# Conv stage: order of sigmoids, shifted copies, depthwise taps and weight remainders changed on ScalarE and VectorE

### Which function is being tuned?

```python
def _conv_module(h, w1, b1, w_dw, b_dw, ln_g, ln_b, w2, b2):
    z = h @ w1 + b1                       # 1024 -> 2048
    a, g = jnp.split(z, 2, axis=-1)
    z = a * jax.nn.sigmoid(g)             # gate
    zp = jnp.pad(z, ((0, 0), (CONV_WIDTH - 1, 0), (0, 0)))   # width 31
    z = lax.conv_general_dilated(zp, w_dw[:, None, :], window_strides=(1,), padding='VALID',
        dimension_numbers=('NWC', 'WIO', 'NWC'), feature_group_count=D_CONV) + b_dw
    z = jax.nn.silu(_layernorm(z, ln_g, ln_b))
    return z @ w2 + b2                    # "projection" below
# then x = x + conv, RMSNorm, SwiGLU FFN, final RMSNorm
```

### Which lines change?

ScalarE: three of the eight `add_b2` come behind the first sigmoid; `sigmoid(2)` to `sigmoid(4)` come one step earlier among the halves of `stack`; the `high` of projection units 3, 4 and 5 move (3 ahead of `sigmoid(6)`, 4 and 5 in between the SiLUs); the copy to `x_tok` comes behind the last SiLU. VectorE: fewer taps of tile 2 ahead of `glu(3)`, more of tile 6 ahead of `glu(7)`; `low` of unit 0 moves from behind the taps of tile 2 to behind those of tile 4, `low` of unit 1 in among the statistics, and `low` of units 2 to 7 in among the splits of the SiLU's results. No operation is added or left out. TensorE's list and the loads' order stay.

```diff
--- before.py
+++ after.py
@@ -1119,42 +1119,44 @@
                 se.wait_ge(taps_done, i + 1)
                 se.activation(y_mm[:, i, :], ps[:, 5 + i % 2, 0:OWN], ACT.Identity, bias=gain("c_bdw", MM_TILES[i])).then_inc(y_copied, 1)
 
-            for n in range(NT):
+            for n in range(5):
                 add_b2(n)
             sigmoid(0)
+            for n in range(5, NT):
+                add_b2(n)
             sigmoid(1)
+            sigmoid(2)
             stack(1, 0)
-            sigmoid(2)
+            sigmoid(3)
             stack(1, 1)
             high(PROJ_UNIT)
-            sigmoid(3)
+            sigmoid(4)
+            stack(2, 0)
             high(PROJ_UNIT + 1)
-            stack(2, 0)
-            sigmoid(4)
+            sigmoid(5)
             stack(2, 1)
+            copy_y(0)
             high(PROJ_UNIT + 2)
-            sigmoid(5)
+            high(PROJ_UNIT + 3)
+            sigmoid(6)
             stack(3, 0)
-            copy_y(0)
-            sigmoid(6)
             stack(3, 1)
             copy_y(1)
-            high(PROJ_UNIT + 3)
             sigmoid(7)
             stack(4, 0)
             copy_y(2)
+            copy_y(3)
             se.activation(small[:, 62:63], eps, ACT.Sqrt)
-            copy_y(3)
             copy_y(4)
-            high(PROJ_UNIT + 4)
             se.wait_ge(y_moments, 1)
             se.activation(small[:, 58:59], small[:, 57:58], ACT.Sqrt, bias=eps).then_inc(ln2_root, 1)
             se.activation(small[:, 63:64], eps, ACT.Silu)
-            high(PROJ_UNIT + 5)
             for n in range(NT):
                 se.wait_ge(s_turned, n // 3 + 1)
                 se.activation(s_all[:, n, :], s_turn(n), ACT.Silu, scale=gain("c_ln_g", n), bias=gain("c_ln_b", n)).then_inc(s_silu, 1)
-                if n == 3:
+                if n in (2, 4):
+                    high(PROJ_UNIT + 3 + n // 2)
+                if n == NT - 1:
                     se.wait_ge(x_turned, 1)
                     se.activation(x_tok[:, :], ps[:, 2:4, :].rearrange("p a n -> p (a n)"), ACT.Copy).then_inc(x_tok_ready, 1)
 
@@ -1536,24 +1538,23 @@
             stack(0, 1)
             glu(1)
             glu(2)
-            taps(0, 0, 18)
+            taps(0, 0, 15)
             glu(3)
-            taps(0, 18, CONV_W)
-            low(PROJ_UNIT)
+            taps(0, 15, CONV_W)
             glu(4)
             taps(1, 0, 16)
             glu(5)
             taps(1, 16, CONV_W)
-            low(PROJ_UNIT + 1)
-            low(PROJ_UNIT + 2)
+            low(PROJ_UNIT)
             glu(6)
-            taps(2, 0, 20)
+            taps(2, 0, 22)
             glu(7)
             stack(4, 1)
-            taps(2, 20, CONV_W)
-            low(PROJ_UNIT + 3)
-            for g in range(3):
-                stats(g)
+            taps(2, 22, CONV_W)
+            stats(0)
+            low(PROJ_UNIT + 1)
+            stats(1)
+            stats(2)
             ve.wait_ge(y_stats, NT)
             ve.bn_aggr(small[:, 56:58], ln_sums[:, :]).then_inc(y_moments, 1)
             ve.wait_ge(ln2_root, 1)
@@ -1568,8 +1569,8 @@
                 ve.tensor_copy(s_hi[:, n, :], s_all[:, n, :]).then_inc(s_hi_ready, 1)
                 ve.wait_ge(s_hi_ready, n + 1)
                 ve.tensor_tensor(s_lo[:, n, :], s_all[:, n, :], s_hi[:, n, :].bitcast(F32), ALU.subtract).then_inc(s_ready, 1)
-            for j in range(4, NT):
-                low(PROJ_UNIT + j)
+                if n >= 2:
+                    low(PROJ_UNIT + n)
             low(FFN_UNIT[1])
             ve.wait_ge(x_tok_ready, 1)
 
```

### Where does the old version spend its time?

The page is one execution under the profiler, slowest core; times in us unless marked ns, Lnnn a source line. Parts: engine busy times, 40 slices in busy tenths (PEclk is TensorE's granted clock), DMA queues, the critical chain, the costliest instruction groups (busy, mean ns, idle before and its releaser), DMA issues.

```text
span 470.5 us, 7765 instructions; the slowest of 8 cores (466.8 to 470.5 us)
## 1 busy us (share of the span) xinstructions
PE 443.9 (94%) x3068; PEld 366.7 (78%) x3068; DVE 328.0 (70%) x560; ACT 276.6 (59%) x425; POOL 13.7 (3%) x16
## 2 busy tenths in 40 slices
PE   4999999999989999999999999999779799999995
PEld 4889888888868967677787766998757578889883
DVE  1988356034562886977679661769977969998992
ACT  3941250133347667766467643588676699878972
POOL 1720000000000000000000000000000000000000
PEclk9999999999999999999999999999988899999998
DMA  7999992043200877878389999875543899989921
GB/s 208 333 246 318 320 338 79 0 148 123 89 1 2 256 236 266 262 251 252 111 251 322 346 299 331 269 265 180 202 157 125 267 312 311 335 290 320 355 100 45
DMA packets 19923, 104.94 MB, mean 223 GB/s; under 512 B 2352, under 2 KB 5296, under 8 KB 8752
## 3 DMA queue, kind: packets, MB, share of 16 engines
q1 hardware_dynamic: 19744, 104.28, 67.5%
q10 hardware_dynamic: 144, 0.18, 0.3%
HBM read 103.93 MB, written 0.52 MB: 222 GB/s over the span
## 4 chain that ended last, share of the span: by engine, by line
PE 78%; DVE 11%; ACT 5%; POOL 2%; DMA 2%; issue 1%; SPq 0%; ACTq 0%; DVEq 0%; POOLq 0%
PE ps L665 14%; PE ps L669 14%; PE ps L666 13%; PE ps L516 9%; PE ps L693 7%; DVE acc L1511 4%; PE ps L480 4%; PE ps L630 4%; POOL band_sumsq L435 2%; DVE w_lo L1370 2%; PE ps L611 2%; PE ps L531 2%; DMA x_raw<-in_x_band 2%; PE ps L545 1%; PE ps L678 1%
## 5 line engine op out<-in xcount | busy, mean ns | idle before, releaser
L1370 DVE TENSOR_TENSOR w_lo<-wring,w_hi 128x1024 fp32r<-128x1024 f32 (+1 forms) x148 | 167.4, 1162 | 32.4 <-ACT w_hi L997 29.9
L997 ACT ACTIVATE w_hi<-wring 128x1024 fp32r<-128x1024 f32 (+1 forms) x148 | 146.9, 1015 | 57.0 <-PE ps L669 55.1
L669 PE MATMUL ps<-w_hi,h_lo 128*128 128x512 f32 (+1 forms) x192 | 72.2, 376 | 2.5 <-DVE h_lo L1585 2.5
L665 PE MATMUL ps<-w_hi,h_hi 128*128 128x512 f32 (+1 forms) x192 | 74.1, 386 | 0.0
L666 PE MATMUL ps<-w_lo,h_hi 128*128 128x512 f32 (+1 forms) x192 | 71.9, 374 | 0.0
L669 PEld LDWEIGHTS ps<-w_hi,h_lo 128*128 128x128 f32 x192 | 36.5, 190 | 9.5 <-DVE h_lo L1585 3.0
L665 PEld LDWEIGHTS ps<-w_hi,h_hi 128*128 128x128 f32 x192 | 36.5, 190 | 8.7 <-issue 2.5
L666 PEld LDWEIGHTS ps<-w_lo,h_hi 128*128 128x128 f32 x192 | 36.6, 191 | 6.0
L665 PE MATMUL ps<-w_hi,a_hi 128*128 128x512 f32 x88 | 35.6, 405 | 0.0
L669 PE MATMUL ps<-w_hi,a_lo 128*128 128x512 f32 x88 | 34.7, 395 | 0.0
L666 PE MATMUL ps<-w_lo,a_hi 128*128 128x512 f32 x88 | 34.7, 394 | 0.0
(11 more groups left out here) (229 smaller groups left out, 702.3 us busy)
## 6 DMA issues: line engine op xcount, KB each, us to landing
wring<-in_w_up SPq DMA_DIRECT2D x40, 1024.0 KB, 7.6
wring<-in_w_dn SPq DMA_DIRECT2D x22, 1024.0 KB, 10.3
wring<-in_w_mix SPq DMA_DIRECT2D x13, 1024.0 KB, 15.7
wring<-in_w_conv SPq DMA_DIRECT2D x8, 1024.0 KB, 10.8
wring<-in_w_up_last SPq DMA_DIRECT2D x8, 512.0 KB, 6.3
wring<-in_w_proj SPq DMA_DIRECT2D x4, 1024.0 KB, 6.0
x_raw<-in_x_band SPq DMA_DIRECT2D x8, 352.0 KB, 8.6
bias<-in_near SPq DMA_DIRECT2D x1, 1024.0 KB, 20.2
```

The costliest lines, as they stand in the source:

```text
L665: pe.matmul(into, x_hi, w_hi[:, buf, cols], start=start, stop=False)
L669: return pe.matmul(into, x_lo, w_hi[:, buf, cols], start=False, stop=stop)
L997: se.activation(w_hi[:, buf, 0:words], unit_in(j), ACT.Copy).then_inc(hi_ready, 1)
L1370: ve.tensor_tensor(w_lo[:, buf, 0:words], unit_in(j), w_hi[:, buf, 0:words].bitcast(F32), ALU.subtract).then_inc(lo_ready, 1)
```

### How fast was the old version?

| what | value |
|---|---|
| profiled execution, time | 472.34 us |
| its span, slowest core (core 7) | 470.5 us (8 cores: 466.8 to 470.5) |
| TensorE / VectorE / ScalarE busy | 94% / 70% / 59% |
| chain that ended last | TensorE 78%, VectorE 11%, ScalarE 5% |
| granted TensorE clock, mean of core 7 | 0.986 |
| conv stage, from the first conv products to the first product of the projection | 293.94 to 351.44 us |
| projection, from its first product to the last addition of its result to `x_tok` | 351.44 to 365.15 us |
| one half of `stack` on ScalarE, eight copies | 2.73 us |
| one tap on VectorE | 0.27 us from start to start (15 in 4.02 us) |
| one remainder (`low`) | 1.16 us (mean of 148) |
| taps of one tile on TensorE, 64 products | 1.95 us (four tiles), 2.91 us (the last) |

### What happened to the run time?

The edit saved 1.1% of the run time.

The changed kernel took 467.14 us (median, 466.64 to 467.71) against 472.7 us; the ratio is 0.9889 (95% interval 0.9877 to 0.99), so 1.1% faster. The profiled execution has a span of 464.8 us on its slowest core, which is now core 1 (all: 462.2 to 464.8), at a mean clock of 0.983. It began its conv products at 295.05 us of its span, core 7 before at 293.94, so places are compared from that product on.

The account below looks back on a forecast made before the run. VectorE was taken to set the pace up to the last gate, TensorE after the change. Gains of 3.7 (last gate), 0.9 (last taps) and 0.8 us (SiLUs) summed to 5.4, for 467.3 us, range 465.3 to 469.9.

Parts of the forecast that it names:

- The last gate, 3.7 us sooner: Conv stage: last pair of chunks ends near 333.5 us, sigmoid and gate follow at 334.6 instead of 338.25, bound by TensorE.
- sheds three remainders before the last gate, 3.5 us: VectorE in the conv stage: three remainders leave its list ahead of the last gate, 3.5 us, against 0.5 for two taps.
- Last taps at full clock, 0.9: TensorE's last taps, 2.91 us where others took 1.95: with its idle time before them gone, 0.9 us gained.
- The rounding out of the SiLUs' way, 0.8: At the SiLUs: a weight rounding of 1.04 us no longer stands in the way, 0.8 us gained.
- I count nothing: Projection: six remainders among the splits cost nothing; VectorE is done near 356.3 us, TensorE wants its last unit near 356.9.
- The strongest way to slower: TensorE runs the whole projection at the lower clock: 39 products add 7.6 us, for 474.9 us; chance of slower 0.04.
- The FFN and its loads shift along: After the projection: the FFN and its loads, freed 4 us earlier, should shift along.

### Why was the prediction right?

It said 467.3 us; 467.14 was measured. The main cause of the gain is that the conv stage ends sooner: on the slowest cores the aggregate of the statistics comes 5.6 us sooner behind the first conv product (48.03 instead of 53.59), because VectorE's list of gates and taps, which ran without idle time to the last gate, starts and ends sooner. The third sigmoid is no longer queued behind half a stack of copies, so the gate that starts this list comes 3.3 us sooner, and two remainders (2.3 us) have left it; the last gate falls 4.1 us sooner, then bound by TensorE. With ScalarE's order and the cuts of the taps alone, the kernel took 0.9918 of its time, with the last gate 2.8 us sooner and the aggregate at 49.35; with the remainders moved alone it took 0.995, with the last gate 2.0 us sooner. Of the 5.6 us, the 1.5 behind the last gate come mostly from the clock, which no longer falls in the last taps.

Point by point, with the terms of the sum:

- The last gate, 3.7 us sooner, as TensorE's last pair of chunks becomes the bound: it was 4.1, and the bound is the one named (the sigmoid starts 0.04 us behind the pair). The mechanism was right, the size 0.4 short: the pair ended 0.2 us sooner than said, and the gate follows its end by 0.83 us, not 1.1.
- VectorE "sheds three remainders before the last gate, 3.5 us": wrong. It sheds two, 2.3 us. The remainder of unit 0 only moves from behind the taps of tile 2 to behind those of tile 4. It cost the sum nothing, since TensorE's bound came first in any case; alone, the moved remainders brought 2.0 us at the gate.
- Last taps at full clock, 0.9: right for the taps (1.96 instead of 2.91 us). But the clock had been down from the turn before them on, and from the start of that turn to the start of the taps 1.25 us passed, now 0.74. From gate to aggregate 1.45 us were gained. Of these 1.1 are the clock's, as a core of the kernel before that kept the full clock there took 8.14 us where core 7 took 9.28; the other 0.3 goes with the two taps moved ahead of the last gate (8.15 us at full clock without that cut, 7.82 with it), a term that the sum left out. That the wait of TensorE brought the clock down is read from kernels with different waits (3.06 us: seven cores of eight slow; 1.93: four; 1.35 or none: none), not from a run that changed the wait alone.
- The rounding out of the SiLUs' way, 0.8: 0.82 measured from the aggregate to the first SiLU, and with two roundings put back the stage ended 0.8 us later.
- "I count nothing" for six remainders among the splits: this step failed, though the sum hid it. It set VectorE's 1.6 us for a unit against a TensorE that starts at the lower clock, as on core 7 before, and so wants its last unit near 356.9 us. TensorE started at 2.4 GHz, where it needs 1.4 us for a unit, and waits for VectorE: the projection took 13.4 us where four cores of the kernel before had needed 12.1 to 12.2. With the remainders cut to an eighth it took 12.1. Against the slowest core of before, which began its projection at the lower clock and took 13.7, this still looks like a gain of 0.3.
- The strongest way to slower, a projection at the lower clock to its end, did not come: it ran at full clock on seven of eight cores, and the eighth took 13.7 us.
- The FFN and its loads shift along: yes, 105.35 us for the rest on core 7 before, 105.33 after.

The sum of the stage on core 7 is thus 4.1 + 1.45 + 0.8 + 0.3, or 6.7 us, not 5.4, and its span fell by just that, from 470.5 to 463.8. On the other cores the stage gained 5.0 to 6.6 us, least (5.0 to 5.2) on three that had run the projection at full clock before. The time fell by 5.6 us, as it goes by the slowest core, which after the change was one that started its conv products 1.1 us later than core 7 before; these starts differ from core to core in either kernel (293.3 to 294.2 us before, 293.8 to 295.1 after). So the agreement to 0.2 us is luck: the terms were 1.3 us short in sum, and a late start took 1.1 back.

The moved remainders bring nearly nothing on balance. With all of them put back and the rest of the change kept, the kernel took 478.39 us beside 478.51 for the changed one on the same chip. They free 1.3 us at the last gate; with VectorE pacing the projection most of it is paid back there (12.5 against 13.4 us).

### What carries over to other kernels?

When an engine's list is one chain, look at the first wait in it, not at its total: here one sigmoid queued behind 2.7 us of copies held up a list that never idled again; its 3.3 us, less 0.5 for two taps put ahead of the last gate, came through as 2.8 us there when that part of the change was made alone. Work moved out of a busy stretch has to be paid for where it lands: ask how long the neighbour engine needs for a step there at its full clock, not at the one that the old trace happened to have. And a sum over stages holds for a core against itself; the time is that of whichever core is slowest.

### What did the runs show of the hardware?

- Where TensorE no longer waited 3.06 us ahead of the turn of tile 3, the granted clock stayed at 1.00 in the last taps (0.66 before) and they took 1.96 instead of 2.91 us. With a wait of 1.93 us they were slow on four cores of eight, with 1.35 on none of sixteen.
- The changed kernel, in a later run, had its FFN at a granted clock of 0.81 on cores 2 to 5, with the rest of the span at 116 to 118 us instead of 104 to 106, while the places up to the first product of the projection repeated to 0.02 us. In every run on these two chips, of whichever kernel, that clock came to cores in pairs (0 and 1, 2 and 3, 4 and 5, 6 and 7): one pair to all four, with no pair split.
- The products of 512 columns followed each other in 0.43 us at the lower clock and in 0.233 us at full clock, less than twice as fast. The Trainium skill, "TensorE: Matmul & The Clock Gate", Part 1, gives 426.7 and 215.7 ns for back-to-back products. The trace agrees with the first; the second is below what this kernel, with a weight load before each product, showed.
